# Hybrid layer: 31-tap convolution read from PSUM, modulation rows by TensorE in column groups, states combined by GpSimd

**Profile.** How to read it: one execution, slowest core, us unless ns; L and a number is a source line. 1 busy time by engine, 2 the same in 40 slices (tenths; PEclk the granted TensorE clock), 3 DMA queues, 4 the chain that set the end, 5 groups by cost and what they waited for, 6 DMA issues and landing times.

```text
span 701.7 us, 8254 instructions; the slowest of 8 cores (693.3 to 701.7 us)
## 1 busy us (share of the span) xinstructions
PE 601.2 (86%) x2998; PEld 512.3 (73%) x2998; DVE 607.2 (87%) x942; ACT 314.7 (45%) x517; POOL 385.1 (55%) x212
## 2 busy tenths in 40 slices
PE   7889796567877886769995999999999999999970
PEld 3159795536877775769574849999999989899950
DVE  1559999999999999996999696888888888888877
ACT  2242535044796955656831263434343434343430
POOL 0027876904496794903443156466656565656543
PEclk9999899769898997868886888999999999999995
DMA  8977634004052346116481354344444444444311
GB/s 261 332 232 225 224 152 121 1 0 122 3 178 92 106 135 180 32 60 222 133 275 57 106 180 150 120 126 143 126 137 133 136 133 133 137 127 142 107 76 60
DMA packets 23625, 95.04 MB, mean 135 GB/s; under 512 B 2720, under 2 KB 2848, under 8 KB 21280
## 3 DMA queue, kind: packets, MB, share of 16 engines
q1 hardware_dynamic: 22576, 90.83, 40.4%
q10 hardware_dynamic: 1008, 3.67, 1.8%
HBM read 93.44 MB, written 1.05 MB: 135 GB/s over the span
## 4 chain that ended last, share of the span: by engine, by line
DVE 61%; PE 21%; issue 7%; DMA 5%; ACT 5%; SPq 1%; DVEq 0%; ACTq 0%
DVE work L1366 23%; DVE work L1051 12%; PE ps L509 9%; DVE work L1348 7%; PE ps L634 5%; DMA work<-x_win 5%; PE ps L582 3%; DVE work L1064 3%; PE ps L597 3%; DVE work L1129 2%; ACT work L920 2%; DVE x L1019 2%; DVE work L1086 2%; DVE work L1107 2%; DVE x L1352 1%
## 5 line engine op out<-in xcount | busy, mean ns | idle before, releaser
L1408 POOL TENSOR_TENSOR ring<-work,ring 128x1024 fp32r<-128x1024 f32 x82 | 205.3, 2514 | 186.0 <-ACT ring L709 186.0
L509 PE MATMUL ps<-x,ring 128*128 128x384 f32 (+1 forms) x1344 | 252.4, 347 | 11.4 <-POOL ring L1408 6.8
L509 PEld LDWEIGHTS ps<-x,ring 128*128 128x128 f32 x1344 | 244.6, 195 | 17.9 <-POOL ring L1408 10.2
L1366 DVE SCALAR_TENSOR_TENSOR work<-ps,work 128x252 f32<-128x252 f32 (+1 forms) x352 | 167.2, 480 | 32.7 <-ACT work L920 22.5
L509 PE MATMUL ps<-x,keep 128*128 128x260 f32 (+2 forms) x864 | 120.1, 302 | 12.4 <-DVE work L1064 12.4
L509 PEld LDWEIGHTS ps<-x,keep 128*128 128x128 f32 x864 | 117.5, 202 | 14.5 <-issue 13.8
L1051 DVE SCALAR_TENSOR_TENSOR work<-work,pars 128x384 f32<-128x384 f32 x100 | 95.7, 1007 | 0.8
L709 ACT ACTIVATE ring<-work 128x1024 fp32r<-128x1024 f32 x82 | 83.9, 1047 | 15.4 <-DMA work<-w_mix 14.2
L1428 POOL TENSOR_SCALAR work<-work,mod 128x260 f32<-128x260 f32 x64 | 71.4, 1128 | 21.5 <-DMA work<-x_slot 21.5
L582 PE MATMUL ps<-work 128*128 128x256 f32 (+2 forms) x176 | 50.7, 450 | 32.4 <-DVE work L1064 19.1
L677 PE MATMUL ps<-ring,x 128*128 128x512 f32 x264 | 67.0, 403 | 6.5 <-POOL ring L1408 5.9
(11 more groups left out here) (140 smaller groups left out, 618.2 us busy)
## 6 DMA issues: line engine op xcount, KB each, us to landing
work<-w_up SPq DMA_DIRECT2D x44, 512.0 KB, 3.9
work<-w_ada SPq DMA_DIRECT2D x32, 512.0 KB, 5.3
work<-w_mix SPq DMA_DIRECT2D x24, 512.0 KB, 5.5
work<-w_down SPq DMA_DIRECT2D x22, 512.0 KB, 3.6
work<-x_slot SPq DMA_DIRECT2D x8, 1040.0 KB, 6.5
work<-w_ada SPq DMA_DIRECT2D x8, 1024.0 KB, 18.8
work<-gate ACTq DMA_DIRECT2D x7, 512.0 KB, 4.1
work<-rows SPq DMA_DIRECT2D x2, 1024.0 KB, 6.5
```

Of the source, the lines that this page charges most:

```text
L509: mm = pe.matmul(dst, w[:, a, k * P:(k + 1) * P], x[:, b, k, lo:lo + n], start=k == 0 and i == 0, stop=k == KT - 1 and i == 2)
L1366: v.scalar_tensor_tensor(out=part, in0=z_of(p, s)[:, dr:dr + OWN // GRID_W, at:at + w], scalar=tap_w[:, p, s, k:k + 1], in1=part, op0=ALU. ...
L1408: g.tensor_tensor(hi[:, 1], land[LAND_OF[i]], hi[:, 0].bitcast(F32), ALU.subtract).then_inc(w_lo, 1)
```

**Starting point.**

| | us |
|---|---|
| median of 3 runs | 702.44 (700.34 to 705.1) |
| profiled execution, its own time | 703.61 |
| its span (slowest core, core 5) | 701.7 |
| PE busy | 601.2 (86%) |
| DVE busy | 607.2 (87%) |
| ACT busy | 314.7 (45%) |
| POOL busy | 385.1 (55%) |

**Reference program.**

```python
sh1, sc1, g1, sh2, sc2, g2 = split(silu(c) @ w_ada + b_ada, 6)      # (1024,) @ (1024, 6144); same for c_ctx
cv, cg, rx, rg = split(modulate(x, sh1, sc1) @ w_in, 4)             # each 512 wide
u = dwconv1d(cv * sigmoid(cg), conv_w, conv_b, 15, 15)              # 31 taps, depthwise
y_cv = silu(layer_norm(u))
xr = dwconv1d(rx, rg_conv_w, rg_conv_b, 2, 1)                       # 4 taps; context and latent tokens
# both directions, context first; the latent scan starts from the context's final state
r, i = sigmoid(xr @ wa + ba), sigmoid(xr @ wx + bx)                 # block-diagonal
a = exp(-8 r softplus(-lambda)); h_t = a_t h_(t-1) + sqrt(1 - a_t^2) (i xr)_t
y_rg = (h_forward + h_backward) * gelu(rg)
x = layer_norm(alpha x + g1 * (concat(y_cv, y_rg) @ w_out))
x = layer_norm(alpha x + g2 * conv_ffn(modulate(x, sh2, sc2)))      # 1024 -> 2 x 2816 -> 1024, 3x3 depthwise
```

**Modification.**

- `conv_input` writes u over its own PSUM bank, the DVE taps read it there, and ScalarE copies it to SBUF for its own five taps. The four banks of u are 5, 6, 7 and 3; the banks of the other window projections and their order change with that (rg before rx).
- Weight tiles of the window stage land in three buffers in place of two.
- The 16 rows of w_ada for sh2 and sc2 are multiplied by TensorE, four at a time into four groups of 32 PSUM partitions, copied by ScalarE, and summed and turned by small matmuls with a two-column constant. The first modulation chunks use the same four groups and a padded silu(c). The row copy of c is gone.
- GpSimd forms the parts of all start states that come from the context and accumulates the window's start; VectorE keeps one step per slot.
- The order of VectorE's work in the first stage is changed with that.

The diff, cut to its core:

```diff
-TILES = [(k, g) for g in range(GT) for k in (W_CG, W_CV)] + [(W_RX, g) for g in range(GT)] \
-    + [(W_RG, g) for g in range(GT)] + [(W_OUT, k) for k in range(GT)] + [(W_OUT2, k) for k in range(GT)]
+TILES = [(k, g) for g in range(GT) for k in (W_CG, W_CV)] + [(W_RG, g) for g in range(GT)] \
+    + [(W_RX, g) for g in range(GT)] + [(W_OUT, k) for k in range(GT)] + [(W_OUT2, k) for k in range(GT)]
...
-N_LAND, N_LAND_FFN = 2, 4
+N_LAND, N_LAND_MID, LAND_FFN = 3, 2, (0, 1, 3, 4)
 _wide = AT[(W_UP, NP)] + 4
-LAND_OF = [i % N_LAND for i in range(_wide)] + [(i - _wide) % N_LAND_FFN for i in range(_wide, len(TILES))]
+LAND_OF = [i % N_LAND for i in range(AT[(W_OUT, 0)])] + [i % N_LAND_MID for i in range(AT[(W_OUT, 0)], _wide)] \
+    + [LAND_FFN[(i - _wide) % len(LAND_FFN)] for i in range(_wide, len(TILES))]
...
-ADA_BUF = [EARLY_BUF + n for n in range(N_EARLY)] + [n % 2 for n in range(N_EARLY, ADA_COLS)] \
-    + [X_BUF + i for i in range(4)] + [0, 1, ROW_BUF] + [0, 1, X_BUF + 3, ROW_BUF] * 2 + [0]
+ADA_BUF = [EARLY_BUF + n % N_EARLY for n in range(ADA_COLS)] + [X_BUF + i for i in range(4)] + [0, 1, ROW_BUF] + [0, 1, X_BUF + 3, ROW_BUF] * 2 + [0]
+QUAD = 4
...
+                elif n < ADA_COLS:
+                    s.wait_ge(row_quad, before[-1] // QUAD + 1)
                 elif before:
-                    m = before[-1]
-                    s.wait_ge(*((ada_dve, m + 1) if m < ADA_COLS else (ada_pe, m + 1 - ADA_COLS)))
+                    s.wait_ge(ada_pe, before[-1] + 1 - ADA_COLS)
+                elif ADA_BUF[n] == ROW_BUF:
+                    s.wait_ge(w_lo, AT[(W_OUT, 0)])
+                elif ADA_BUF[n] < X_BUF:
+                    s.wait_ge(input_done, 2)
...
-            s.dma_start(silu_row, c_row).then_inc(crow_in, 16)
+            weights(2)
             ada(0)
             ada(1)
-            for i in range(2, 4):
+            for i in range(N_LAND, AT[(W_OUT, 0)]):
                 weights(i)
-            for i in range(4, AT[(W_OUT, 0)]):
-                weights(i)
-                if i < 2 + N_EARLY:
-                    ada(i - 2)
-                elif i == 2 + N_EARLY:
+                n = 2 * (i - 2) if i < 6 else 2 * (i - 3)
+                if i != 6 and n < ADA_COLS:
+                    ada(n)
+                    ada(n + 1)
+                elif i == 13:
+                    s.wait_ge(row_quad, ADA_COLS // QUAD)
...
-                    mm = pe.transpose(ps[:, 4 + i, 2 * t:2 * t + 2], ada_rows[:, at:at + P], ident[0:2, 0:2])
+                    mm = pe.matmul(ps[:, 4 + i, 2 * t:2 * t + 2], ada_rows[:, at:at + P], row_sum, start=True, stop=True)
                 mm.then_inc(ada_col_mm, 1)
+
+            def quad(j):
+
+                return slice(j * (P // QUAD), (j + 1) * (P // QUAD))
 
             for i in range(N_CHUNK):
                 for k in range(KT):
@@ -529,33 +543,72 @@
                         turn_chunk(i - 1)
                     if k % (KT // 2) == 0:
                         pe.wait_ge(ada0_in[i][2 * k // KT], 16)
-                    mm = pe.matmul(ps[0:2, i, :], silu_c[:, k, :], ada0[:, i, k, :], start=k == 0, stop=k == KT - 1)
+                    mm = pe.matmul(ps[quad(k % QUAD), i, :], silu_pad[:, k, :], ada0[:, i, k, :], start=k < QUAD,
+                                   stop=k >= QUAD)
                 mm.then_inc(ada0_mm, 1)
             turn_chunk(N_CHUNK - 1)
 
+            def row_part(c, h):
+
+                for k in range(h * QUAD, (h + 1) * QUAD):
+                    n = c * KT + k
+                    pe.wait_ge(ada_in[ADA_BUF[n]], 16 * ADA_BUF[:n + 1].count(ADA_BUF[n]))
+                if c == 1 and h == 0:
+                    pe.wait_ge(rows_out, 1)
+                for half in range(2):
+                    for k in range(h * QUAD, (h + 1) * QUAD):
+                        mm = pe.matmul(ps[quad(k % QUAD), ROW_BANK + half, :], silu_pad[:, k, :],
+                                       ada_land[ADA_BUF[c * KT + k]][:, half * HALF:(half + 1) * HALF],
+                                       start=h == 0, stop=h == 1)
+                mm.then_inc(row_quad, 1)
+
+            def row_columns():
+                pe.wait_ge(rows_out, 2)
+                for i in range(ADA_COLS):
+                    mm = pe.matmul(ps[:, ROW_BANK, i:i + 1], ada_rows[:, i * P:(i + 1) * P], row_sum[:, 0:1],
+                                   start=True, stop=True)
+                mm.then_inc(row_cols, 1)
...
             for g in range(GT):
-                for i, (kind, done) in enumerate(((W_CG, cg_mm), (W_CV, cv_mm))):
-                    pe.wait_ge(w_lo, AT[(kind, g)] + 1)
-                    if i == 0 and g >= 2:
-                        pe.wait_ge(u_out, g - 1)
-                    columns(ps[:, 4 + 2 * (g % 2) + i, 0:WCOLS], (kind, g), x_split[WINDOW], 0, WCOLS,
-                            window_split if g == i == 0 else None).then_inc(done, 1)
+                pe.wait_ge(w_lo, AT[(W_CG, g)] + 1)
+                if g >= 1:
+                    pe.wait_ge(cg_out, g)
+                columns(ps[:, CG_BANK, 0:WCOLS], (W_CG, g), x_split[WINDOW], 0, WCOLS,
+                        window_split if g == 0 else None).then_inc(cg_mm, 1)
+                pe.wait_ge(w_lo, AT[(W_CV, g)] + 1)
+                columns(u_ps(g, 0, WCOLS), (W_CV, g), x_split[WINDOW], 0, WCOLS).then_inc(cv_mm, 1)
+                if g >= 1:
+                    row_part((g - 1) // 2, (g - 1) % 2)
+            for g in range(GT):
+                pe.wait_ge(w_lo, AT[(W_RG, g)] + 1)
+                if g == 0:
+                    pe.wait_ge(cg_out, GT)
+                elif g >= 2:
+                    pe.wait_ge(rg_out, g - 1)
+                columns(ps[:, RG_BANK[g], 0:WIN], (W_RG, g), x_split[WINDOW], PAD, WIN).then_inc(rg_mm, 1)
+                if g == 1:
+                    row_part(1, 1)
+            row_columns()
             for g in range(GT):
                 pe.wait_ge(w_lo, AT[(W_RX, g)] + 1)
-                columns(ps[:, g, 0:WIN + RG_K], (W_RX, g), x_split[WINDOW], PAD - RG_L, WIN + RG_K).then_inc(rx_mm, 1)
-            for g in range(GT):
-                pe.wait_ge(w_lo, AT[(W_RG, g)] + 1)
-                pe.wait_ge(u_out, 3 + g // 2)
-                columns(ps[:, 4 + g, 0:WIN], (W_RG, g), x_split[WINDOW], PAD, WIN).then_inc(rg_mm, 1)
+                if RX_BANK[g] in RG_BANK:
+                    pe.wait_ge(rg_out, GT)
+                elif RX_BANK[g] == ROW_BANK:
+                    pe.wait_ge(row_sums, 1)
+                columns(ps[:, RX_BANK[g], 0:WIN + RG_K], (W_RX, g), x_split[WINDOW], PAD - RG_L, WIN + RG_K)\
+                    .then_inc(rx_mm, 1)
 
             def recurrent_inputs(q, groups):
                 pe.wait_ge(h_lo, q)
                 for g in groups:
                     pe.wait_ge(tap, 12 * (q - 1) + TAPPED[g])
+                    if q == CONTEXT:
+                        pe.wait_ge(gate_out, 8 * 2)
+                        if g in U_BANK:
+                            pe.wait_ge(conv_tap, GT * (MAIN_K + 1))
...
-                if u == 0:
-                    pe.wait_ge(rg_out, GT)
-                elif u > 1:
+                if u > 1:
                     pe.wait_ge(gate_out, 8 * u)
+                if u == 2:
+                    pe.wait_ge(conv_tap, GT * (MAIN_K + 1))
...
+            def copy_u(g):
+                a.wait_ge(u_out, g + 1)
+                a.activation(upad[:, g, :], u_ps(g, 0, WCOLS), ACT.Copy).then_inc(u_copied, 1)
+
+            def rows_copy(c):
+                a.wait_ge(row_quad, 2 * (c + 1))
+                a.activation(ada_rows[:, c * D:(c + 1) * D].rearrange("p (h f) -> p h f", f=HALF),
+                             ps[:, ROW_BANK:ROW_BANK + 2, :], ACT.Copy).then_inc(rows_out, 1)
+
+            def side_taps(g, js=range(SIDE_N)):
...
-                    a.wait_ge(ada_dve, N_EARLY)
+                    a.wait_ge(row_quad, ADA_COLS // QUAD)
                 elif u == 3:
                     a.wait_ge(factor, 2 * 2)
                 elif u >= 4:
-                    a.wait_ge(unit_done, u - 3)
+                    a.wait_ge(from_step, FROM_READ[u - 2])
+                    if u >= 6:
+                        a.wait_ge(unit_done, u - 5)
...
-            a.wait_ge(crow_in, 16)
-            a.activation(silu_row, silu_row, ACT.Silu).then_inc(row_silu, 1)
             high(2)
             high(3)
             for g in range(GT):
+                if g >= 1:
+                    copy_u(g - 1)
                 a.wait_ge(cg_mm, g + 1)
                 if g >= 2:
                     a.wait_ge(u_out, g - 1)
-                a.activation(sg[g % 2], ps[:, 4 + 2 * (g % 2), 0:WCOLS], ACT.Tanh, scale=0.5).then_inc(cg_out, 1)
+                a.activation(sg[g % 2], ps[:, CG_BANK, 0:WCOLS], ACT.Tanh, scale=0.5).then_inc(cg_out, 1)
                 high(4 + 2 * g)
-                high(5 + 2 * g)
+                if g == GT - 1:
+                    rows_copy(0)
                 if g >= 1:
                     side_taps(g - 1)
```

(179 more changed lines are left out.)

82 lines of the change are left out of this document (35 added, 47 removed).

**Predicted.** VectorE was taken as the limit from 50 to 325 us; it loses some 72 us, but TensorE's 58 idle us less 20 us of row matmuls cap the gain at about 38; half to two thirds, 27 us, gives 675 us, range 656 to 692.

**Effect.** The edit saved 1.2% of the run time.

| | before | after |
|---|---|---|
| median, us | 702.22 | 694.38 |
| ratio, with its 95% interval | | 0.988 (0.9836 to 0.9923) |
| profiled execution, its own time, us | 703.61 | 694.48 |
| its span (slowest core), us | 701.7 | 692.6 |
| spans of the eight cores, us | 693 to 702 | 680 to 693 |

The kernel became about 8 us faster, where 27 were forecast and the range began at a gain of 10. VectorE gave up 86 us of work. Three groups of VectorE in the changed kernel answer to the earlier trace rows; the columns are the same.

What follows compares the result with a forecast made beforehand.

Steps and rivals of the forecast that it cites:

- the price of the relief: Convolution taps on VectorE: 1007 ns from SBUF against 602 ns from PSUM, 100 steps, an estimated 40 us saved.
- the share of it that reaches the end: Whole kernel: about half to two thirds of the cap set by TensorE's idle time was expected as gain, 27 us.
- a tap from PSUM takes 0.6 us and 40 us are saved: 31-tap convolution on VectorE: 100 tap steps at near 0.6 us from PSUM, 100 x 0.405 = 40 us saved.
- VectorE loses some 72 us together: VectorE, 50 to 325 us: taps 40, row products 25.0 plus 1.3 of accumulator reads, state copies and start sums about 6.
- TensorE gains 20 us of row matmuls, less if the column groups overlap: TensorE, 50 to 325 us: 32 added row matmuls at 619 ns make 20 us, less if the four column groups overlap.
- the cap without overlap: TensorE's 58 idle us in the 275 us stretch, less 20 us of row matmuls, cap the gain at about 38 us.
- TensorE's 58 idle us cap the gain and half to two thirds of the cap are reached, 27 us: 50 to 325 us: gain capped at about 38 us, or 58 with full overlap; 27 us expected, so 675 us.
- in-order waits bite: Before 200 us: late waits idle VectorE as long as it saved, GpSimd steps lengthen scans; about 708 us, slower over 1% 0.05.
- the way to 708 us: Strongest case for a slower kernel: in-order waits and GpSimd state steps, about 708 us; slower by over 1% 0.05.
- the wait for all conv taps: The context's projections now wait for all conv taps; in the 708 us case this leaves VectorE idle before 200 us.
- The late recurrent projections of the window: TensorE: the window's recurrent projections now come last; in the 708 us case this leaves VectorE idle before 200 us.
- the state steps on GpSimd: State copies (3.7 us) and some start sums move from VectorE to GpSimd, about 6 us; the 708 us case has them lengthen scans.

**Why the prediction was wrong.**

The forecast was 675 us (656 to 692); measured were 694.38. The direction was right and the price of the relief was right, but the share of it that reaches the end was not. In what follows the front is the time until TensorE starts the window's gates, and the slots are the time from the context's gates to the output projection.

**The main cause.** Freed from VectorE, the kernel ran into TensorE's own queue in the front and into the changed order of work just behind it, and both had been lengthened by the change. With the conv taps of the kernel before cut by 41.8 us of VectorE time and nothing else touched, it took 671.97 us: that relief alone is worth 32 us. The change gives VectorE the same relief (tap work 95.7 to 55.5 us) and more, and gained 8. It gave most of the difference back at two places:

- Front, TensorE. With the sh2 and sc2 row work left out of the changed kernel it took 673.66 us, 21 less, and the window's gates started at 123.4 us in place of 142.7. The row matmuls are cheap (8.2 us in the mean of the cores), but 16 turning matmuls of one column cost another 5.7 us (7.0 on the slowest core), both at a place where TensorE is already full. Waits for ScalarE's row copies add 3.7 us in the mean. On the slowest core the queue of transfers waited for the last row group before it sent the next weight tile, the conversion of that tile started 8.0 us later, and ScalarE, in program order, had it ahead of the second row copy, for which TensorE then stood 3.75 us. The granted clock fell there as well: to 0.50 from 118 to 130 us on the slowest core, where with the row work left out every core was granted 1.00 from 100 to 118 us. The four recurrent projections that follow took 19.4 us in the mean instead of 17.3.
- Behind the front, order. GpSimd had the modulation of the next block behind the window's factors, and VectorE the input products ahead of the context's last taps, and TensorE stood 11.6 us for those taps. Both put back, the stretch from the window's gates to the context's shrank from 50.1 to 36.1 us and the kernel took 688.94 us. With the row work left out and this order undone it took 667.30 us, so the two add up.

That VectorE was no longer the limit is shown by the changed kernel with its taps cut to a quarter of their columns: 30 us less work and 693.19 us.

The 32 us and the 667.30 us are of kernels that leave work out. With everything computed, the convolution in PSUM, the row products back on VectorE and both orders put back, the kernel took 686.01 us, a gain of 18; the products back on VectorE without the orders gave 693.51.

**Point by point.**

- That a tap from PSUM takes 0.6 us and 40 us are saved: right, 608 ns and 40.2 us. By the Trainium skill, SBUF — State Buffer, section "Who interferes with whom", a VectorE instruction with two SBUF inputs contends with a GpSimd instruction that reads SBUF, and one with at most one SBUF input, outside the 2-port modes, does not. The traces agree. Counted as busy time per tap over stretches of consecutive taps, the taps from SBUF took 539 ns where GpSimd was busy for less than a tenth of the time (34 taps) and 1390 ns where it was busy for more than nine tenths (32 taps); from PSUM they took 543 and 558 ns (23 and 10 taps).
- That VectorE loses some 72 us together: right in size, 75 us in the stretch, though part came from scans that fell from 1370 to 752 ns and was not in the sum.
- That TensorE gains 20 us of row matmuls, less if the column groups overlap: the groups overlap (8 products in 1.9 us), and with the turning matmuls the row work was 14 us of TensorE in the mean of the cores, so the sum of work was not too small. The 20 us were worked out wrongly all the same: they take 619 ns for one product, while a product is two instructions, and the row they come from has 30.0 us for 32 products; the cap without overlap would have been 28 us and not 38. Priced at nothing were the turning matmuls, the round trip over ScalarE, the lower clock there, and above all the place: the front was nearly full, and there the row work cost 19 us.
- That TensorE's 58 idle us cap the gain and half to two thirds of the cap are reached, 27 us: this step failed. The share had no row behind it, and the idle time of TensorE is not room that relief of VectorE frees. Of the 58 us, 33 lie beyond 150 us, and 32 were still there after the change, among them the 11.6 us for the context's taps and 9.8 us for ScalarE at another place. In the front the idle time did go, from 25 to 10 us, but into new work. What the runs show in its place is a relief worth 32 us by itself, less 19 us of row work in the front and 5 to 7 us of order behind it; that comes near the 8 measured.
- That in-order waits bite was given as the way to 708 us. They did bite, for 14 us of one stretch, through the place of two instructions and not through the wait for all conv taps. That wait appeared only once the order was put back with the products on VectorE, with 3.8 us. The late recurrent projections of the window were not tried alone: they ended at 107 us before and at 145 us after, and the gates start 3.6 us behind them.
- The slots were 10 us shorter, in the mean of the cores. With the products back on VectorE they were 4 shorter, and with the orders put back as well 0.3 shorter. So the shorter slots come in the main from the products' move, and no gain of the state steps on GpSimd is seen; those were not tried by themselves.

**The slowest core.** The mean of the cores fell by 12 us (697 to 685.3) and the kernel's time by 8, since the cores drifted apart: 693 to 702 us before, 680 to 693 after in the profiled executions. In each pair of neighbours (cores 0 and 1, 2 and 3, and so on) one core is 4 to 12 us behind the other, and most of the difference is there at the window's gates. Before, it was at most 2.3 us. With the row work left out it is at most 4.2 us, with the products on VectorE at most 5.1, but with half the rows' transfers left out it stays at 4 to 9 us. The Trainium skill, HBM Reference, says at its head that HBM is shared between NeuronCore pairs; the pairs fit that, and no run here isolates it. The spread's cause is open, beyond that it hangs on the row work on TensorE in the front.

**Still open.** The complete kernel with the products on VectorE and the old orders (686.01 us) is 14 us slower than the kernel before with thinned taps (671.97), though the relief of the taps is nearly the same. Some 4 us of that lie in the front (132.1 for 128.5 us), and its trace shows two things there. The first projection of the window starts at 45.7 us in the mean of the cores in place of 44.2, behind the first modulation chunks in column groups, whose work fell from 30.0 to 14.6 us on the slowest cores while their waits for transfers rose from 5.4 to 13.4. And each core stands 4.3 to 6.9 us for ScalarE near 100 us, where on the slowest core ScalarE's copy of the last u waited for VectorE. Another 6 us lie between the two gates, 3.8 of them the wait for all conv taps. No run isolates these, and none has the convolution in PSUM as its only change. The third landing buffer was never tried alone.

**What to carry to other kernels.**

Before moving work off a full engine, look at what the receiving engine does at that very place, and price every piece of the new path: here the product was cheap, but the small matmuls that turn its result, the waits for the copy between the two and the lower clock there cost more than the product. Check a relief by itself first, by thinning the instruction in the old kernel; that run (32 us) would have shown how much of the gain the rest of the change had to leave alone. When the limit moves, re-read the in-order queues for instructions that stand behind a late wait without needing it: a swap of a few lines was worth 14 us of one stretch and 5 us of the kernel.

**What the runs showed of the hardware.**

- Four column groups of 32 do run together: 8 fp32 products of 512 columns (16 instructions of about 592 ns) take 1.92 us. For the same modulation chunk, 4 products took 3.6 us without groups and 1.9 us in groups. The Trainium skill, TensorE: Matmul & The Clock Gate, section "Part 3: Packing small matmuls — row/col tiling", says that matmuls in different tiles run at the same time; the trace agrees.
- Sixteen fp32 matmuls with one moving column (32 instructions) took 4.3 to 7.0 us over the eight cores, so a product of one column costs 0.27 us or more: small is not cheap. The 7.0 us were at a granted clock of 0.50.
- A short gap in dense work cost clock as well. On the slowest core TensorE stood 3.75 us from 114 us on, then ran the turning matmuls; its granted clock, 1.00 until 116 us, was 0.50 (1.2 of 2.4 GHz) from 118 to 130 us. On another core it stood 0.95 us and the clock fell while the turning matmuls ran. Wait and small matmuls were not separated.
- A tap over 96 columns took 589 ns on average from SBUF and 309 ns from PSUM.
